# A two-branch attention layer on eight cores: another opening on VectorE, a fourth place for weights, a finer order of matmuls

## The chip, the cores and the metric

The kernel runs on the 8 cores of one Trainium2 chip. The metric is the device time of one execution in microseconds (us), which is that of the slowest core. Each core computes two of the 16 blocks of 128 rows of the output; nothing is exchanged between cores. Engines: TensorE (PE, its weight loads PEld), VectorE (DVE), ScalarE (ACT), GpSimd (POOL), SyncE (SP, which here only issues DMAs).

## The reference

One layer on 2048 rows of width 1024. Everything is computed from the normed rows `h`.

```python
def hybrid_layer(x, w_in, b_in, sinks, rel_bias, w_br_a, w_br_b, w_out, g_pre, g_post):
    h = rms_norm(x, g_pre)
    z = jnp.einsum('bsd,dp->bsp', h, w_in) + b_in
    qa, ka, va, ga, qf, kf, vf, gf, fz, ma, mb = split_columns(z)
    ya = swa_sink_attention(...) * jax.nn.silu(ga)      # window of two chunks, 8 heads
    log_f = jax.nn.log_sigmoid(fz)
    yb = forgetting_attention(..., log_f) * jax.nn.silu(gf)  # causal, over all 2048 rows, 8 heads
    merged = (jax.nn.sigmoid(ma) * jnp.einsum('bsw,wd->bsd', ya, w_br_a)
              + jax.nn.sigmoid(mb) * jnp.einsum('bsw,wd->bsd', yb, w_br_b))
    out = jnp.einsum('bsd,de->bse', merged, w_out)
    return x + rms_norm(out, g_post)
```

## The kernel before

Each core keeps keys and values of all 16 blocks (it computes them itself) and queries, gates and outputs of its own two. A float32 product is made of three float16 products: each operand is split into a high and a low part, and high x high, high x low and low x high are summed in PSUM. So each panel of 128 weight columns is loaded in float32, its high part is written by ScalarE or GpSimd, its low part by VectorE or GpSimd ("split" of a panel), and a "job" of 24 matmuls (8 slices of the depth x 3) uses it.

The object `Schedule` writes one list of steps; each engine walks the list and does its part of each step, in that order, with semaphores between them. The stages:

- **Opening** (0 to about 45 us). x tiles 0 and 1 (own blocks) come transposed. ScalarE squares a tile by halves (step `columns`), VectorE reduces the squares over the depth slices (L1248), TensorE sums over partitions with a matrix of ones (job `ss`, L1472), ScalarE takes the root, VectorE the reciprocal and the product with x times the norm weight (`norm`, L1276); x times the norm weight (`x_gain`) is made by GpSimd (L867, L875). ScalarE and VectorE then write the high and low part of `h_own`. Value panels v0 to v3 and key panels k0 to k3 are split meanwhile. The first value jobs run in passes of 8 matmuls, high parts first. From tile 2 on, the scale comes from rows that are squared in natural order (`sq`), and is broadcast by a matmul of ones with a diagonal (L1482). A small matmul `rel` (L1679) builds the table of relative positions; TensorE waits for the DMA of its operand there, ahead of the first key job.
- **Values and keys** of tiles 3 to 15 (to about 220 us), nearly all TensorE, with the query jobs between them.
- **Own keys, values, gates** (`ka`, `va`, `gate`, to about 235 us). The jobs of this stage use weight panels in a ring of 3 places, `w_ring`; a panel is split when its place comes free. ScalarE and VectorE copy `va` out (L1210, L1213), and gate job 0 uses the bank of the second `va` job.
- **Attention** (to 345 us): 8 heads after one another, in a hand-written order `ORDER`, with gate jobs (`gate`, `mg`) as filling between its steps. `YT` transposes the result of a pair of heads, `y`, `y_hi`, `y_lo` make it an operand.
- **Tail**: branch jobs `br` 0 to 7 (L1496), merged by VectorE and ScalarE, and output products `out` (L1661), then the norm of the rows and four stores.

SyncE issues every DMA in program order on one queue and itself waits where a buffer must be free. Its list starts with x tile 0 and the constants, the value panels, tile 1, then k0, k1 and rows, `rel`, tiles of piece 2, panel k2, tiles of piece 3 and panel k3 (the last two are `w_stage` transfers 6 and 7).

## Time and profile before

| what | us |
|---|---|
| time before, median of 3 runs | 392.81 (392.8 to 394.83) |
| the profiled execution | 395.53 |
| its slowest span (core 3) | 393.8 |
| spans of the other seven cores | 390.0 to 392.6 |
| TensorE busy on core 3 | 367.6 (93%) |
| VectorE, ScalarE, GpSimd busy | 260.2, 210.7, 88.5 |

A timeline row gives the start and length of a group of like instructions, and in brackets how long the engine had been idle and what ended that. With TensorE at 93% the idle stretches of TensorE, and not the busy shares of the others, show where time can be had. The granted clock is 1.00 at 2.4 GHz and 0.50 at 1.2 GHz.

### The profile page before, as it was taken

The page shows a single profiled execution, that of the slowest core. Times are in us where ns is not written, and L with a number is a line of the kernel's source. Part 1 is how long each engine was busy: PE and PEld are TensorE (multiplying, and loading weights), DVE is VectorE, ACT ScalarE, POOL GpSimd, SP SyncE. Part 2 cuts the span into 40 slices and gives each one's busy share as a digit, 9 for nine tenths or more (in the row PEclk, how much of TensorE's full clock was granted, in tenths as well). Part 3 has the DMA queues.
Part 4 walks back from the last instruction along what each step waited for, and adds up shares of the span by engine and source line. Part 5 has one row for each costly group of instructions (what it writes and reads, how often), then busy time and mean ns, then how long its engine had stood idle before and what let it go on. Part 6 is the DMA issues. An engine that isn't in the chain of part 4 may idle for free.

```text
span 393.8 us, 8162 instructions; the slowest of 8 cores (390.0 to 393.8 us)
## 1 busy us (share of the span) xinstructions
PE 367.6 (93%) x3101; PEld 284.3 (72%) x3101; DVE 260.2 (66%) x658; ACT 210.7 (54%) x447; POOL 88.5 (22%) x101
## 2 busy tenths in 40 slices
PE   1599799999999999999999899999999999899994
PEld 1478588556886468874588778888898888786651
DVE  2866866338463635453327477998899898677775
ACT  3575662725553453523335365676687668374623
POOL 3388300400431130402020014412222212100000
PEclk9999899999999999999999999999999999999998
DMA  7998976251246131110130545876755538857002
GB/s 178 309 331 270 251 252 218 55 213 55 105 163 226 43 109 54 55 55 0 37 45 13 151 123 209 240 205 192 215 153 176 178 92 263 277 188 284 7 0 107
DMA packets 18063, 59.99 MB, mean 152 GB/s; under 512 B 1994, under 2 KB 3434, under 8 KB 18026
## 3 DMA queue, kind: packets, MB, share of 16 engines
q1 hardware_dynamic: 18026, 59.48, 48.2%
q8 instruction: 25, 0.41, 0.5%
q14 instruction: 12, 0.10, 0.1%
HBM read 58.19 MB, written 1.28 MB: 151 GB/s over the span
## 4 chain that ended last, share of the span: by engine, by line
PE 70%; DMA 10%; DVE 9%; ACT 5%; issue 3%; SPq 2%; POOL 1%; DVEq 0%
PE bank L1523 33%; PE bank L1516 19%; DMA w_stage<-w_p 8%; PE bank L1496 5%; PE bank L1661 4%; PE bank L1598 3%; PE bank L1646 3%; DMA x_stage<-x_tiles 3%; DVE w_ring L1240 2%; DVE scores_odd L1359 1%; DVE probs_t L1395 1%; PE bank L1623 1%; ACT w_ring L1061 1%; PE bank L1482 1%; PE bank L1625 1%
## 5 line engine op out<-in xcount | busy, mean ns | idle before, releaser
L1523 PE MATMUL bank<-h_own,w_ring 128*128 128x256 f16 (+1 forms) x792 | 93.0, 274 | 1.6 <-issue 1.6
L1523 PEld LDWEIGHTS bank<-h_own,w_ring 128*128 128x128 f16 x792 | 76.3, 98 | 12.5 <-issue 1.7
L1516 PE MATMUL bank<-wv,h_chunks 128*128 128x260 f16 x672 | 78.3, 277 | 0.2 <-DVE h_chunks L1303 0.2
L1516 PEld LDWEIGHTS bank<-wv,h_chunks 128*128 128x128 f16 x672 | 66.4, 99 | 11.0 <-issue 0.4
L1523 PE MATMUL bank<-h_chunks,wk 128*128 128x512 f16 (+1 forms) x384 | 74.1, 352 | 0.0
L1523 PEld LDWEIGHTS bank<-h_chunks,wk 128*128 128x128 f16 x384 | 37.5, 98 | 33.9
L1240 DVE SCALAR_TENSOR_TENSOR w_ring<-w_stage,w_ring 128x1024 f16<-128x1024 f32 x42 | 51.7, 1231 | 7.4 <-ACT w_ring L1061 6.1
L1182 DVE SCALAR_TENSOR_TENSOR keys<-bank,bias,keys 64x512 f16<-64x512 f32 (+1 forms) x40 | 25.7, 643 | 45.4 <-ACT keys L988 44.9
L988 ACT ACTIVATE keys<-bank,bias 64x512 f16<-64x512 f32 (+1 forms) x40 | 23.8, 596 | 46.2 <-PE bank L1523 45.9
L918 POOL TENSOR_SCALAR w_ring<-w_stage 128x1024 f16<-128x1024 f32 x19 | 20.8, 1095 | 87.3 <-PE bank L1523 82.5
L1124 ACT ACTIVATE probs_t<-bank 128x512 f16<-128x512 f32 x40 | 23.6, 589 | 24.9 <-PE bank L1646 24.9
L981 ACT ACTIVATE values<-bank 128x256 f16<-128x256 f32 x32 | 12.2, 381 | 31.8 <-PE bank L1516 31.6
L1395 DVE SCALAR_TENSOR_TENSOR probs_t<-bank,probs_t 128x512 f16<-128x512 f32 x40 | 26.9, 683 | 2.9 <-ACT probs_t L1124 2.9
L897 POOL TENSOR_TENSOR h_chunks<-x_stage,h_chunks 128x2048 f16<-128x2048 f32 x5 | 20.4, 4073 | 34.1 <-ACT h_chunks L1081 34.1
L1289 DVE SCALAR_TENSOR_TENSOR x_stage<-x_stage,data,bank 128x256 f32<-128x256 f32 (+1 forms) x64 | 24.7, 457 | 0.1
L1061 ACT ACTIVATE w_ring<-w_stage 128x1024 f16<-128x1024 f32 x23 | 24.2, 1053 | 0.7 <-DMA w_stage<-w_p 0.4
L1170 DVE SCALAR_TENSOR_TENSOR forget_z<-bank,data 128x4 f32<-128x4 f32 x32 | 5.2, 163 | 29.0 <-ACT values L981 28.7
L1496 PE MATMUL bank<-y_t,w_ring 128*128 128x256 f16 x192 | 21.9, 273 | 0.6 <-DVE y_t L1427 0.6
L1598 PE MATMUL bank<-keys,q 128*128 128x128 f16 (+3 forms) x112 | 21.6, 296 | 0.4 <-DVE peak L1359 0.3
L906 POOL COPY q<-q 64x256 f16<-64x256 f16 x16 | 6.3, 395 | 68.5 <-ACT q L995 41.8
L1661 PE MATMUL bank<-w_out,merged 128*128 128x512 f16 x96 | 21.7, 379 | 0.0
L1496 PEld LDWEIGHTS bank<-y_t,w_ring 128*128 128x128 f16 x192 | 18.7, 98 | 4.1 <-ACT merge_gates L1017 0.8
(174 smaller groups left out, 558.9 us busy)
## 6 DMA issues: line engine op xcount, KB each, us to landing
w_stage<-w_p SPq DMA_DIRECT2D x44, 512.0 KB, 4.7
x_stage<-x_tiles SPq DMA_DIRECT2D x16, 512.0 KB, 6.0
c_row<-forget_c SPq DMA_DIRECT2D x8, 576.0 KB, 4.5
x_rows_early<-x_natural SPq DMA_DIRECT2D x8, 512.0 KB, 7.0
w_out_stage<-w_p SPq DMA_DIRECT2D x8, 512.0 KB, 5.9
x_rows<-x_natural SPq DMA_DIRECT2D x7, 512.0 KB, 8.0
c_row<-forget_c SPq DMA_DIRECT2D x8, 448.0 KB, 4.5
w_stage_early<-w_v SPq DMA_DIRECT2D x2, 520.0 KB, 9.0
```

Of the source, the lines that this page charges most:

```text
L988: ins = act.activation(k_st[rows, 2 * i + odd, cols], src[rows, 0:cols.stop - cols.start], ACT.Identity, bias=bias(b32, "kf", i, rows))
L1061: act.activation(w_parts(panel)[0], w_in_stage(panel), ACT.Copy, scale=SC_W).then_inc(w_hi, 1)
L1124: act.activation(pt[:, v % RING, 0, 0:n], tp[t % 2][:, 0:n], ACT.Copy, scale=SC_P).then_inc(pt_hi, 1)
L1182: ins = dve.scalar_tensor_tensor(out=k_st[other, 2 * i + odd, cols], in0=src[rows, 0:cols.stop - cols.start], scalar=bias(b32, "kf", i, ro ...
L1240: dve.scalar_tensor_tensor(out=w_parts(panel)[1], in0=w_in_stage(panel), scalar=SC_W, in1=w_parts(panel)[0], op0=ALU.mult, op1=ALU.subtrac ...
L1289: dve.scalar_tensor_tensor(out=x_k, in0=x_k, scalar=data[:, D_G + k:D_G + k + 1], in1=inverse, op0=ALU.mult, op1=ALU.mult).then_inc(normed ...
L1395: dve.scalar_tensor_tensor(out=pt[:, v % RING, 1, 0:n], in0=tp[t % 2][:, 0:n], scalar=SC_P, in1=pt[:, v % RING, 0, 0:n], op0=ALU.mult, op1 ...
L1496: ins = pe.matmul(dst[:, br * OWN:(br + 1) * OWN], w[a][:, br * PAIRS + k, :], y_t[:, b, br, k, :], start=i == 0, stop=i == len(todo) - 1)
L1516: ins = pe.matmul(dst[:, 0:2 * VP], h_of(c, a)[:, k, t * P:(t + 1) * P], wv16[:, b, k, 2 * g * VP:2 * (g + 1) * VP], **flags)
L1523: ins = pe.matmul(dst[:, 0:n_cols], w[a][:, k, :], h_of(c, b)[:, k, 0:n_cols], **flags)
L1598: ins = pe.matmul(to, q16[:, 1, part, h, cols], k_st[:, h, s0 * P:(s0 + b - a) * P], start=part == 0, stop=part == 1 and not mask)
L1661: ins = pe.matmul(out_bank[t][half][:, :], m16[:, a, k, t * P:(t + 1) * P], w_out16[:, k, b, half * D // 2:(half + 1) * D // 2], start=k = ...
```

## The change

1. **Opening.** The constants (`data`: norm weight, biases) get a DMA of their own behind the two halves of tile 0. VectorE adds halves of the squares (a TENSOR_TENSOR of 128x256) where it reduced them, and TensorE sums two slices per half, 4 matmuls of ones where there were 2. `x_gain` is made by VectorE, in two instructions per tile. The high part of v1 is made by GpSimd, that of v0 by ScalarE behind the root. The passes of the first value jobs are split by panel where a panel is late (`PASSES`): matmuls of 130 columns, 16 for 8. TensorE does 8 matmuls of ones at its start and 6 behind the first sums, into bank 7, that nobody reads.
2. **DMA order.** Tiles of piece 2, then panels k2 and k3, then `rel`, then rows; the tiles of piece 3 follow the rows. Of w_out's panels 2 are loaded at the last `bias` step where there were 4, and `x_own` and `g_post` are loaded in the tail.
3. **A fourth place** `w_spare` for weight panels, from the last `sq` step on (it lies where `x_rows` was). One split moves ahead of job `ka`, one behind `bias` of head 0.
4. **Half jobs.** Step `first` does the first half of a job. Twelve matmuls of `mg` 0,7 stand ahead of the last product with values, twelve of `mg` 1,7 ahead of the last `YT`, and 18 of `br` 0 (pairs 0 to 2) ahead of the wait for the last `y_lo`.
5. **End.** In the last two output steps the halves of block 1 are finished one after the other, and VectorE's last instructions interleave the two blocks.

```diff
@@ opening and DMA order @@
-        self.pool_hi = [st[1] for st in self.steps[first:] if st[0] == "split" and st[1][0] in ("gate", "mg")]
+        self.pool_hi = [("v", 1)] + [st[1] for st in self.steps[first:] if st[0] == "split" and st[1][0] in ("gate", "mg")]
...
             load_x(0)
+            sp.dma_start(data[:, :], data_c).then_inc(consts_loaded, 16)
             load_w(0)
...
             load_rows(EARLY_X + 1)
+            load_x(2)
+            load_w(6)
+            load_w(7)
             sp.dma_start(rel[:, :], rel_c).then_inc(rel_loaded, 16)
...
-                    elif st[0] == "split" and plan.stage_no[st[1]] + WST >= EARLY:
+                    elif st[0] == "split" and plan.stage_no[st[1]] + WST >= 8:
                         load_w(plan.stage_no[st[1]] + WST)
-                    elif st[0] == "hilo" and st[1] + 2 < len(PIECES):
+                    elif st[0] == "hilo" and 4 <= st[1] + 2 < len(PIECES):
                         load_x(st[1] + 2)
                     elif st[0] == "sq":
                         load_rows(tiles_before(st[1]) + st[2] + 2)
+                        if st == ("sq", 2, 1):
+                            load_x(3)
...
-                        dve.tensor_reduce(x_sums[:, p, half, :], x_square[:, k_half(half), :].rearrange("p k n -> p n k"),
-                                          AX.X, ALU.add).then_inc(columns_summed, 1)
+                        squares = x_square[:, k_half(half), :]
+                        dve.tensor_tensor(x_sums[:, half, :, :], squares[:, 0:KT // 4, :], squares[:, KT // 4:KT // 2, :],
+                                          ALU.add).then_inc(columns_summed, 1)
+                    dve.wait_ge(consts_loaded, 16)
+                    for half in range(2):
+                        gain = data[:, D_G + half * KT // 2:D_G + (half + 1) * KT // 2]
+                        ins = dve.tensor_tensor(x_gain[:, p, k_half(half), :], xs[:, p, 0, k_half(half), :],
+                                                gain.unsqueeze(2).to_broadcast([P, KT // 2, P]), ALU.mult)
+                    ins.then_inc(x_gained, 1)
...
+            def keep_busy(n):
+                for _ in range(n):
+                    pe.matmul(bank[7][:, 0:P], ones[:, :], ones[:, :], start=True, stop=True)
+
+            keep_busy(8)
...
+                if st == ("norm", 0):
+                    keep_busy(6)
@@ the fourth place @@
+        for p in self.ring:
+            if RING not in taken and self.steps.index(("split", p)) > last_square:
+                taken[RING] = None
+            r = min(taken, key=lambda q: -1 if taken[q] is None else taken[q])
+            self.place_of[p], self.freed_by[p] = r, taken[r]
...
-        own_jobs(2 + FILL_FIRST)
+        split_ahead()
+        own_jobs(2 + FILL_FIRST, split_later=1)
...
+                    if (kind, h, g) == ("bias", 0, 1):
+                        split_ahead()
@@ half jobs @@
+                    if (kind, h, g) == ("PV", H - 1, SWA):
+                        add(("first", last[1]))
...
+                            add(("job", last[1]))
                             self.jobs.append(todo.pop(0))
+                            add(("first", last[2]))
+                        elif kind == "y":
+                            self.jobs.append(todo.pop(0))
+                            add(("job", last[2]))
+                            add(("first", ("br", 0)))
...
+                    todo = [(k, br, a, b) for k in range(PAIRS) for br in range(2) for a, b in ((0, 0), (0, 1), (1, 0))]
+                    at = begun.get(j, 0)
+                    end = len(todo) if to_end else (PAIRS - 1) * 6
+                    pe.wait_ge(y_lo_done, PAIRS if to_end else PAIRS - 1)
@@ loads of the tail @@
-                        for k in range(WST_OUT):
+                        for k in range(WST_OUT // 2):
                             load_w_out(k)
-                        sp.dma_start(x_nat[:, :, :], x_own.rearrange("(t p) d -> p t d", p=P)).then_inc(tail_loaded, 16)
-                        sp.dma_start(g_row[:, :], g_post).then_inc(tail_loaded, 16)
```

SyncE's DMAs from k0 to the row loads that wait for a square, before:

```order
L771 DMA w_stage_early<-w_p 128x1024
L761 DMA x_rows_early<-x_natural 128x1024
L771 DMA w_stage_slots<-w_p 128x1024
L761 DMA x_rows<-x_natural 128x1024
L798 DMA rel<-rel 32x328
L755 DMA x_stage<-x_tiles 128x1024 x2
L771 DMA w_stage<-w_p 128x1024
L755 DMA x_stage<-x_tiles 128x1024 x2
L771 DMA w_stage<-w_p 128x1024
L761 DMA x_rows_early<-x_natural 128x1024
L761 DMA x_rows<-x_natural 128x1024
```

and with the change:

```order
L803 DMA w_stage_early<-w_p 128x1024
L793 DMA x_rows_early<-x_natural 128x1024
L803 DMA w_stage_slots<-w_p 128x1024
L793 DMA x_rows<-x_natural 128x1024
L787 DMA x_stage<-x_tiles 128x1024 x2
L803 DMA w_stage<-w_p 128x1024 x2
L834 DMA rel<-rel 32x328
L793 DMA x_rows_early<-x_natural 128x1024
L793 DMA x_rows<-x_natural 128x1024
L787 DMA x_stage<-x_tiles 128x1024 x2
```

`rel`, which stood ahead of piece 2, now stands behind the two `w_stage` loads (k2 and k3), and piece 3 (the second `x_tiles x2`) behind the rows.

VectorE from the last key jobs to the second `va` job (`values_swa_f` is its first instruction of each `va` job, `w_ring` the low part of a panel), before:

```order
L1182 SCALAR_TENSOR_TENSOR keys<-bank,bias_52,keys 64x256 x4
L1203 SCALAR_TENSOR_TENSOR keys_swa<-bank,bias_52,keys_swa 64x256
L1203 SCALAR_TENSOR_TENSOR keys_swa<-bank,bias_52,keys_swa 64x128
L1203 SCALAR_TENSOR_TENSOR keys_swa<-bank,bias_52,keys_swa 64x256
L1203 SCALAR_TENSOR_TENSOR keys_swa<-bank,bias_52,keys_swa 64x128
L1240 SCALAR_TENSOR_TENSOR w_ring<-w_stage,w_ring 128x1024
L1210 TENSOR_TENSOR values_swa_f_100<-bank,bias_52 128x128
L1213 TENSOR_TENSOR values_swa<-values_swa_f_100,values_swa 128x2x64
L1210 TENSOR_TENSOR values_swa_f_100<-bank,bias_52 128x128
```

and with the change:

```order
L1211 SCALAR_TENSOR_TENSOR keys<-bank,bias_52,keys 64x256 x4
L1269 SCALAR_TENSOR_TENSOR w_ring<-w_stage,w_ring 128x1024
L1232 SCALAR_TENSOR_TENSOR keys_swa<-bank,bias_52,keys_swa 64x256
L1232 SCALAR_TENSOR_TENSOR keys_swa<-bank,bias_52,keys_swa 64x128
L1232 SCALAR_TENSOR_TENSOR keys_swa<-bank,bias_52,keys_swa 64x256
L1232 SCALAR_TENSOR_TENSOR keys_swa<-bank,bias_52,keys_swa 64x128
L1239 TENSOR_TENSOR values_swa_f_101<-bank,bias_52 128x128
L1242 TENSOR_TENSOR values_swa<-values_swa_f_101,values_swa 128x2x64
L1239 TENSOR_TENSOR values_swa_f_101<-bank,bias_52 128x128
```

The low part of a panel moved from between `keys_swa` and `va` to ahead of `keys_swa`.

TensorE from the last products with values (`values_swa`) to the first output product (`h_own,w_ring` are the gate jobs, `y_t` the branch jobs), before:

```order
L1623 MATMUL bank<-values_swa,probs_t 128x128
L1625 MATMUL bank<-values_swa,probs_t 128x64
L1623 MATMUL bank<-values_swa,probs_t 128x128
L1625 MATMUL bank<-values_swa,probs_t 128x64
L1523 MATMUL bank<-h_own,w_ring 128x256 x24
L1651 MATMUL bank<-ident,y_natural 128x128 x4
L1523 MATMUL bank<-h_own,w_ring 128x256 x24
L1496 MATMUL bank<-y_t,w_ring 128x256 x72
L1661 MATMUL bank<-w_out_113,merged 128x512 x12
L1496 MATMUL bank<-y_t,w_ring 128x256 x24
```

and with the change, from the same product on (ahead of it 12 matmuls of the gate job have run, at a place further up, behind the last product of group 3):

```order
L1681 MATMUL bank<-values_swa,probs_t 128x128
L1683 MATMUL bank<-values_swa,probs_t 128x64
L1592 MATMUL bank<-h_own,w_ring 128x256 x24
L1709 MATMUL bank<-ident,y_natural 128x128 x4
L1592 MATMUL bank<-h_own,w_ring 128x256 x12
L1560 MATMUL bank<-y_t,w_spare 128x256 x24
L1560 MATMUL bank<-y_t,w_ring 128x256 x48
L1719 MATMUL bank<-w_out_114,merged 128x512 x12
```

The gate job that ran behind the last `YT` now runs half ahead of it, and the 24 matmuls of the first branch job use `w_spare`.

## Rows read from the trace of the kernel before

**Rows 1.** The spans of all cores: core, span, mean granted TensorE clock:
```profile
core 1: 392.6 us, clock 0.998
...
core 3: 393.8 us, clock 0.992
```

**Rows 2.** Timeline, core 3, opening: start, us, engine, line, operation, count [idle <-releaser]:
```profile
7.07 1.90 POOL L867 TENSOR_TENSOR x_gain<-x_stage 128x1024 f32<-128x1024 f32 x1 [5.65 <-DMA x_stage<-x_first]
7.45 0.67 SPq L761 DMA_DIRECT2D x_rows<-x_natural  x1
7.68 1.03 DVE L1248 TENSOR_REDUCE x_sums<-x_square 128x128 f32<-128x512 f32 x1 [1.78 <-ACT x_square L1030]
8.16 0.64 SPq L798 DMA_DIRECT2D rel<-rel  x1
...
13.64 3.65 PE L1533 MATMUL bank<-wv,h_own 128*128 128x260 f16 x16 [4.07 <-ACT h_own L1067]
```

**Rows 3.** Core 3 after the opening: TensorE, then VectorE timeline:
```profile
28.21 0.60 PE L1482 MATMUL bank<-diagonal,ones 128*128 128x256 f32 x2
28.73 0.70 PE L1679 MATMUL bank<-rel 32*8 32x320 f32 x2
...
44.87 0.67 PE L1482 MATMUL bank<-diagonal,ones 128*128 128x256 f32 x2 [1.88 <-DVE diagonal L1265]
45.38 7.15 PE L1516 MATMUL bank<-wv,h_chunks 128*128 128x260 f16 x48
...
26.61 1.21 DVE L1265 TENSOR_SCALAR diagonal<-ident,rms 128x128 f32<-128x128 f32 x2
```

**Rows 4.** DMA issues: out<-in, queue, operation, count, KB, us to landing:
```profile
x_rows<-x_natural SPq DMA_DIRECT2D x1, 512.0 KB, 16.0
rel<-rel SPq DMA_DIRECT2D x1, 41.0 KB, 15.5
```

**Rows 5.** ScalarE timeline of core 3, the last two key panels:
```profile
28.03 1.06 ACT L1061 ACTIVATE wk<-w_stage 128x1024 f16<-128x1024 f32 x1 [1.38 <-DMA w_stage<-w_p]
...
33.48 1.06 ACT L1061 ACTIVATE wk<-w_stage 128x1024 f16<-128x1024 f32 x1 [4.12 <-DMA w_stage<-w_p]
```

**Rows 6.** Core 1: ScalarE timeline, then TensorE timeline:
```profile
28.60 1.06 ACT L1061 ACTIVATE wk<-w_stage 128x1024 f16<-128x1024 f32 x1 [2.08 <-DMA w_stage<-w_p]
...
33.01 1.06 ACT L1061 ACTIVATE wk<-w_stage 128x1024 f16<-128x1024 f32 x1 [3.08 <-DMA w_stage<-w_p]
...
44.91 5.26 PE L1516 MATMUL bank<-wv,h_chunks 128*128 128x260 f16 x46
```

**Rows 7.** TensorE of core 3 in stretches of 4 us: busy, granted clock:
```profile
44.00:48.00 4.00, 3.13 (x17) 0.75 0.94 287
48.00:52.00 4.00, 4.00 (x32) 0.83 0.97 303
```

**Rows 8.** Core 3 between keys and attention: TensorE, then VectorE timeline:
```profile
224.94 5.40 PE L1523 MATMUL bank<-h_own,w_ring 128*128 128x256 f16 x48 [1.57 <-issue]
...
222.43 1.23 DVE L1240 SCALAR_TENSOR_TENSOR w_ring<-w_stage,w_ring 128x1024 f16<-128x1024 f32 x1
...
224.56 0.28 DVE L1210 TENSOR_TENSOR values_swa_f<-bank,bias 128x128 f32<-128x128 f32 x1
```

**Rows 9.** Core 3, last head and first branch products: TensorE timeline:
```profile
339.30 0.23 PE L1623 MATMUL bank<-values,probs_t 128*128 128x128 f16 x1 [1.07 <-DVE probs_t L1395]
...
346.16 8.02 PE L1496 MATMUL bank<-y_t,w_ring 128*128 128x256 f16 x72 [0.58 <-DVE y_t L1427]
354.02 2.75 PE L1661 MATMUL bank<-w_out,merged 128*128 128x512 f16 x12
```

**Rows 10.** The same stretch: ScalarE, then VectorE timeline:
```profile
341.13 1.06 ACT L1061 ACTIVATE w_ring<-w_stage 128x1024 f16<-128x1024 f32 x1 [0.44 <-DMA w_stage<-w_p]
...
353.04 0.43 DVE L1232 SCALAR_TENSOR_TENSOR merged<-merged_f,merged 128x256 f16<-128x256 f32 x1 [0.48 <-ACT merged L1095]
```

**Rows 11.** Core 3, end of the program: VectorE timeline:
```profile
385.68 1.33 DVE L1438 TENSOR_TENSOR result_rows<-bank,g_post 128x512 f32<-128x512 f32 x2
```

More of the change, by code:

```diff
@@ L240, in __init__ @@
         split(("v", 3))
-        add(("high", ("v", 0, 1)))
-        add(("low_h", ("v", 0, 1)))
+        for _ in range(3):
+            add(("pass", ("v", 0, 1)))
         add(("norm", 1))
```

254 lines of the change are left out of this document (138 added, 116 removed), and 3 rows, old and new, of the table PASSES.

## The prediction

> **What bounds the kernel now.** I read the spans first [rows 1]: the profiled execution took 395.53 us, its slowest core, core 3, 393.8, and 1.73 lie outside the span. Core 1 follows with 392.6, and core 3's mean clock is lower. Then I set TensorE's busy time (367.6 us) against the span: 26 us are idle, so the kernel is bound by TensorE, and only these idle stretches and the clock can give time. In the TensorE timelines I looked for the idle time in brackets. The largest piece is the opening: TensorE's first passes start at 13.64, with 4.07 of wait just ahead [rows 2]. Then 1.88 before the sums at 44.87 [rows 3], 1.57 before the gate jobs at 224.94 [rows 8], 1.07 and 0.58 in the last head and at the first branch job [rows 9]; the rest lies at the very end, behind the last matmul. For each I looked at what came last there.
>
> **What sets the opening is not its first chain.** SyncE's queue is worked off in order: the rows issued at 7.45 landed 16.0 later, at 23.45, and `rel`, issued at 8.16, 15.5 later, at 23.66 [rows 2, 4]. Key panels k2 and k3 reach ScalarE at 28.03 and 33.48, right at their landing [rows 5]. k3 is also what the wait of 1.88 hangs on: behind it ScalarE and VectorE do the key copies and scales that end in the diagonal. From k3 to the sums it is 44.87 - 33.48 = 11.39.
>
> **The first chain.** The change starts the first passes earlier: no GpSimd product of 1.90 ahead of `norm`, an addition for a reduction of 1.03 [rows 2]. VectorE gains as much as it takes: 2 products of 128x512 per tile, 0.67 each by the like instruction [rows 11], 2.7 in all, plus four additions, against four reductions, 4.1. I take 1.7 to 2 us earlier. The matmuls that nobody reads cost at most 0.3 each at 2.4 GHz (two of 256 columns took 0.60 [rows 3]) and twice that at 1.2: six fill at most 3.6 of the 4.07 idle. What they can give is the clock: 16 matmuls of 260 columns took 3.65 [rows 2], 228 ns each, where 46 took 5.26, 114 ns each [rows 6]; at the higher clock those 16 would save 1.8. But TensorE cannot use all this. Ahead of the first key job it does the sums of tile 2 (28.21), whose diagonal VectorE made at 26.61 to 27.82 [rows 3] from the rows that landed at 23.45. The change does not bring these rows earlier (at most the 0.1 us by which nothing else is moved ahead of them), so TensorE comes to job `rel` at 27.6 to 28.2 either way, after a pause instead of without one. I cost the whole first chain at 0.
>
> **The DMA order gives and takes.** `rel` goes from ahead of piece 2 to behind k3, and piece 3 behind that. Between k2 and k3 lay three transfers of 512 KB (two of piece 3 and k3): 5.45 us on core 3, 4.41 on core 1 [rows 5, 6], so 1.8 and 1.5 each. k3 now comes one transfer behind k2: 28.03 - 0.1 + 1.8 = 29.75 on core 3, 28.60 - 0.1 + 1.5 = 30.0 on core 1, over 3 us earlier, and by 11.39 it would allow the sums at about 41.2: the wait of 1.88 goes. But the operand of `rel` lands behind k3. It landed 0.2 behind the transfer ahead of it [rows 2, 4]; with its 41 KB I take 0.4: **30.15 on core 3, 30.4 on core 1**. TensorE stands there from about 28.2, and the key jobs are queued behind it on TensorE: a new wait of some 2 us. From job `rel` to the value stream it is 45.38 - 28.73 - 1.88 = 14.8 on core 3 with the wait taken out, with about 0.15 more of small waits, which I take out too: 14.6. So the stream starts at 44.8 on core 3 (before 45.38: -0.6) and at 45.0 on core 1 (before 44.91 [rows 6]: 0). Bounds for this item: -0.6 on both and +0.6 on the slowest.
>
> **The clock.** On core 3 the granted clock after the wait of 1.88 was 0.75 and 0.83 [rows 7], and 48 matmuls took 7.15 [rows 3] where 46 took 5.26 on core 1, 5.5 for 48: 1.7 lost, on that core alone. Without that wait it goes: -1.7 on core 3, 0 on core 1. Whether the new wait brings it back on some core is the second case below.
>
> **Fourth place and earlier splits.** The second `va` job's bank is copied out by VectorE at 224.56, which had been held by a low part of a panel at 222.43, 1.23 long [rows 8]; the gate jobs waited 1.57 for the bank. With that instruction ahead of `keys_swa`, where the jobs before cover it, the copy comes 1.23 earlier, and 0.3 more comes from a gate job less in the row before the first scores: -1.5, bounds -1.2 (the split alone) and -1.85. If the cover fails, the 1.23 comes back.
>
> **Half jobs.** Twelve matmuls stand in each of the waits of 1.07 and 0.58 [rows 9]; twelve are about 1.4 us by 114 ns, so both waits are filled: -1.65. What is late next is the first output product: it started at 354.02, when VectorE's low part of `merged` had ended at 353.04 + 0.43 = 353.47 [rows 9, 10]. TensorE would come at 352.4, and the chain to 353.47 starts at `y_t`, which the fill does not move. So 354.02 - 353.47 = 0.55 is the gain, less some 0.15 for the interleaved branch order: -0.4. Of this stretch two things are unknown. ScalarE's wait of 0.44 for a panel at 341.13 [rows 10] may go too, which moves the chain (then up to -1.65). w_out's third panel, no longer loaded beforehand, now is issued in the tail behind two 512 KB transfers and lands near its first use; at 1.8 each for transfers and 1.06 for its high part it can be late by up to 1, so the bound is +0.6.
>
> **End.** VectorE works without a break from 385.68, 1.33 for two products [rows 11]; a reordering of the same instructions gives 0, within 0.2.
>
> **Sum.** Core 3: 393.8 - 0.6 - 1.7 - 1.5 - 0.4 = 389.6. Core 1: 392.6 + 0 - 1.5 - 0.4 = 390.7, now the slowest, with 1.73 outside 392.4, 3.1 under the profiled 395.53. Of this, 1.2 is core 3's excess over core 1 in this one execution, which stands 2.7 above the median; a median run does not have it to lose. So the median gets 392.81 - 1.9 = **390.9**. A measurement here tells about 0.5% from no change, 1.96 us: faster is below 390.85, slower above 394.8.
>
> **Rivals.** **(B) The clock falls after the wait at `rel`.** Before, TensorE was busy through 28.73; now it stands still before the sums of tile 2 and again for 2 us before `rel`, longer than the 1.88 after which core 3's clock fell [rows 3, 7]. For it: that row. Against: core 1 had a like wait there (its stream ran at full pace [rows 6]). Price 1.7, with 390.9: 392.6, no measurable change. The Trainium skill ("TensorE: Matmul & The Clock Gate", section "HAM oscillation — how this bites in real kernels") says that a wait for DMA between bursts of matmuls sends the clock back, and that the burst behind starts cold; by that rule the change's added matmuls warm a clock that `rel` gives away again, and case B would be the likeliest. One core of two here agrees.
>
> **(C) `rel` does not bind.** Its 41 KB could land ahead of k3, or k2 and k3 earlier than I think. Then TensorE goes on at 28.2 and a whole wait of 1.88 goes, on core 1 too, where I put the item at 0: 390.9 - 1.9 = 389.0. Against: `rel` kept its place in the queue in the trace before [rows 4]. The Trainium skill ("DMA: Bandwidth & Descriptors", section "Queues, rings and completion order") says that completion is not first in, first out for one issuing engine; by it C would be open, but here the later transfer landed last.
>
> **(D) Slower.** `rel` lands later still. It is paid one for one by TensorE. From 30.4 it takes 1.9 more (two more transfers' time ahead of it, as between k2 and k3 before) to give 392.8, no gain at all; with the clock of case B lost too, 0.2 more is enough. At the worst landing I can build, 31.6 with the clock lost, it is 390.9 + 1.2 + 1.7 = 393.8; with w_out's third panel late by 1 as well, 394.8 and beyond. **That the change doesn't do what it says** also stands: the matmuls that nobody reads may not lift the clock of the first passes. That costs nothing, since those 1.8 us lie ahead of a wait.
>
> **Chances.** Forecast 0.43 (its own range 390.0 to 392.0), B 0.26 (392.6), C 0.17 (389.0), D 0.09 (393.8, half of it past 394.8), and 0.05 for what I don't see. The forecast's case lies on both sides of 390.85: faster 0.22 + 0.17 + 0.01 = 0.40, same 0.21 + 0.26 + 0.04 = 0.51, slower 0.05 + 0.04 = 0.09. The range takes in C and B with their bounds: 388.8 to 393.5.
>
> **What would show it.** First passes at about 11.8, with most of them at the higher clock. TensorE idle, released by the DMA of `rel`, until 30.1 to 30.4; k3 at ScalarE at 29.8 to 30; the stream start at 44.8 to 45.0 without the 1.88. The granted clock from 26 to 36 decides between the forecast and B, the landing of `rel` between it, C and D. At the gate jobs an idle of under 0.4 for 1.57. In the tail no 1.07 and no 0.58, but a wait ahead of the first or second output product, released by VectorE's `merged` or by w_out. The prediction is wrong if the idle time at 28 to 30 is missing, if the first chain moves the stream start by itself, or if the tail's chain to `merged` moves as a whole.

## The result and the profile after

| | kernel before | kernel after |
|---|---|---|
| median, us (12 runs each) | 392.94 (lowest 392.49) | 397.28 (lowest 395.05) |
| ratio to the kernel before, 95% interval | 1 | **1.0094** [1.0071, 1.0118] |
| profiled execution, us | 395.53 | 395.93 |
| its slowest span | 393.8 (core 3) | 394.2 (core 7) |

The change makes the kernel 0.94% slower, 3.7 us of 392.9, where 1.9 less was forecast. The two profiled executions lie 0.4 apart, far less than the medians, since the one of before was 2.6 above its median and that of after 1.3 below. So the two traces show where the time goes, and the timed runs how much. In some later comparisons the cores had long stretches with a granted clock of 0.81, the kernel before too, and of these runs only the traces are used.

The slowest core of the profile after is core 7, which was the fastest before (390.0). Spans of the kernel after, of all eight cores, in us, with the mean granted clock, of the same cores as in [rows 1] and of core 7:

```profile
core 1: 391.7 us, clock 0.992
...
core 3: 392.9 us, clock 0.989
...
core 7: 394.2 us, clock 0.983
```

Its TensorE timeline up to the second piece of values (start, length, engine, line, operation, tiles, count, idle time before and its releaser; [rows 2, 3] answer to it). Six matmuls of ones stand there as x12, since a float32 matmul leaves two records:

```profile
6.66 1.50 PE L1504 MATMUL bank<-ones 128*128 128x128 f32 x12
10.87 0.63 PE L1617 MATMUL bank<-wv,h_own 128*128 128x130 f16 x8 [2.71 <-ACT h_own L1096]
...
26.75 0.67 PE L1543 MATMUL bank<-diagonal,ones 128*128 128x256 f32 x2
29.35 1.23 PE L1737 MATMUL bank<-rel 32*8 32x320 f32 x2 [1.93 <-DMA rel<-rel]
30.51 13.36 PE L1619 MATMUL bank<-h_own,wk 128*128 128x256 f16 x96
...
46.80 5.48 PE L1585 MATMUL bank<-wv,h_chunks 128*128 128x260 f16 x48
```

The first passes start at 10.87 (before: 12.80 on this core, 13.64 on core 3). TensorE is done with the sums of tile 2 at 27.4, stands still for 1.93 until `rel` lands, and the sums of the next piece follow without a wait, as forecast. But the 96 matmuls of the first key jobs take 13.36; on all eight cores of the kernel before they took 10.65. The granted clock in four stretches of core 7 (us, TensorE busy and instructions, granted clock, DMA share, GB/s) tells why:

```profile
12.00:15.00 3.00, 2.71 (x17) 0.53 0.92 284
27.00:30.00 3.00, 1.07 (x4) 0.88 1.00 336
30.00:33.00 3.00, 3.00 (x14) 0.50 1.03 359
33.00:36.00 3.00, 3.00 (x16) 0.50 0.79 283
```

The first is that of the first passes (below). Directly behind the standstill TensorE runs at 1.2 GHz (0.50) for some 6 us. So it went on six of the eight cores: the key jobs took 11.81 to 13.36 on cores 1 and 3 to 7, and 10.65 on cores 0 and 2. On core 2 the wait was as long (2.23), and the clock stayed:

```profile
30.00:33.00 3.00, 3.00 (x30) 1.00 0.94 333
33.00:36.00 3.00, 3.00 (x30) 1.00 1.01 335
```

ScalarE's timeline shows k2 and k3 (what was 28.03 and 33.48 in [rows 5]), and the DMA issues show `rel`, issued at 11.16 and landed 18.1 later ([rows 4]):

```profile
27.76 1.06 ACT L1090 ACTIVATE wk<-w_stage 128x1024 f16<-128x1024 f32 x1 [2.10 <-DMA w_stage<-w_p]
...
29.13 1.06 ACT L1090 ACTIVATE wk<-w_stage 128x1024 f16<-128x1024 f32 x1
```

```profile
rel<-rel SPq DMA_DIRECT2D x1, 41.0 KB, 18.1
```

The second half of the loss is in the tail. TensorE's timeline of core 7, from the last `YT` to the end (before: [rows 9]):

```profile
342.50 2.78 PE L1560 MATMUL bank<-y_t,w_spare 128*128 128x256 f16 x24
346.15 5.40 PE L1560 MATMUL bank<-y_t,w_ring 128*128 128x256 f16 x48 [0.87 <-DVE w_ring L1269]
351.65 2.75 PE L1719 MATMUL bank<-w_out,merged 128*128 128x512 f16 x12
354.24 2.78 PE L1560 MATMUL bank<-y_t,w_ring 128*128 128x256 f16 x24
358.96 2.75 PE L1719 MATMUL bank<-w_out,merged 128*128 128x512 f16 x12 [1.94 <-DVE merged L1261]
...
384.40 4.04 PE L1719 MATMUL bank<-w_out,merged 128*128 128x512 f16 x18 [0.56 <-DVE merged L1261]
```

The waits of 1.07 and 0.58 that core 3 had before are gone. There are three new ones: 0.87 for a low part of a branch panel, 1.94 ahead of the second output product and 0.56 ahead of the last ones, both for `merged`. ScalarE, then VectorE, show what `merged` hung on (before: [rows 10]):

```profile
354.47 1.06 ACT L1090 ACTIVATE w_out<-w_out_stage 128x1024 f16<-128x1024 f32 x1 [2.47 <-DMA w_out_stage<-w_p]
```

```profile
355.56 1.23 DVE L1269 SCALAR_TENSOR_TENSOR w_out<-w_out_stage,w_out 128x1024 f16<-128x1024 f32 x1 [2.30 <-ACT w_out L1090]
356.70 0.74 DVE L1254 SCALAR_TENSOR_TENSOR branch_products<-merge_gates,bank 128x256 f32<-128x256 f32 x2
...
358.39 0.42 DVE L1261 SCALAR_TENSOR_TENSOR merged<-merged_f,merged 128x256 f16<-128x256 f32 x1 [0.48 <-ACT merged L1124]
```

And SyncE's queue (start, length, engine, line, operation, tiles, count) shows why that panel came late:

```profile
345.92 1.64 SPq L803 DMA_DIRECT2D w_stage<-w_p  x2
347.61 2.30 SPq L810 DMA_DIRECT2D w_out_stage<-w_p  x4
...
353.65 0.58 SPq L847 DMA_DIRECT2D x_own<-x_own  x1
```

The third panel of w_out was issued at 347.61, behind two branch panels, and ScalarE could begin its high part at 354.47. Its place in the buffer had been free all the time: SyncE works in program order and came to it only after the branch panels, which wait for places in the ring. From 335 to 340 us the mean busy share of the DMA engines was 0.01. VectorE's low part of the panel (355.56) stands in VectorE's list ahead of the products that make `merged` of the second step, so TensorE waited for a panel that it needed only one product later. VectorE then works with hardly a pause to the end and never makes it good.

Between these two the gain is there: the wait ahead of the gate jobs, 1.57 in [rows 8], is 0.31.

```profile
223.44 2.78 PE L1592 MATMUL bank<-h_own,w_spare 128*128 128x256 f16 x24 [0.31 <-issue]
```

From five points of TensorE's timeline on two cores (start of `rel`, of the sums of the next piece, of the first scores, of the last `YT`, end of the last matmul, us) the balance can be read:

| | rel | sums | scores | YT | end | span |
|---|---|---|---|---|---|---|
| core 7 before | 29.61 | 43.59 | 227.24 | 338.87 | 384.18 | 390.0 |
| core 7 after | 29.35 | 46.36 | 228.68 | 340.75 | 388.44 | 394.2 |
| core 3 before | 28.73 | 44.87 | 230.18 | 342.36 | 388.02 | 393.8 |
| core 3 after | 29.08 | 44.49 | 226.80 | 339.41 | 387.11 | 392.9 |

Core 7 loses 2.8 up to the sums (it had no wait there before, and from `rel` to the sums it takes 17.0 where the cores that keep the clock take 13.8), wins 1.33 up to the scores, as every core does (183.64 before, without core 3, and 182.31 after), loses 0.4 in the attention (111.6 to 112.5 on the eight cores before, 111.0 to 112.8 after), and 2.4 in the tail (45.3 before, 47.7 after). Core 3 wins back the clock it had lost before at 45 us, and loses in the tail all the same. The time is that of the slowest of eight, and with a fall of the clock on most of them the slowest is nearly always one that has it: in 11 of the 12 timed executions the slowest core has a mean granted clock of 0.980 to 0.986, where the kernel before has 0.992 to 0.998 in its trace.

### The profile page after: what moved, and what is told of

Same layout as the page of the kernel before. It is cut to its first block, busy times and chain, and to the rows that moved or that the text cites. A ratio compares the mean times of both kernels' runs of the same rounds, so it can differ in the third digit from the quotient of the medians.

```text
span 394.2 us, 8302 instructions; the slowest of 8 cores (389.7 to 394.2 us)
## 1 busy us (share of the span) xinstructions
PE 374.1 (95%) x3169; PEld 290.5 (74%) x3169; DVE 260.9 (66%) x662; ACT 209.2 (53%) x445; POOL 90.6 (23%) x100
## 3 DMA queue, kind: packets, MB, share of 16 engines
HBM read 58.23 MB, written 1.28 MB: 151 GB/s over the span
## 4 chain that ended last, share of the span: by engine, by line
PE 68%; DVE 15%; DMA 6%; issue 4%; ACT 3%; SPq 3%; DVEq 0%; ACTq 0%
PE bank L1592 36%; PE bank L1585 19%; DMA rel<-rel 5%; PE bank L1619 3%; DVE probs_t L1433 3%; PE bank L1704 3%; PE bank L1656 2%; DMA w_out_stage<-w_p 2%; DVE w_ring L1269 2%; DVE scores_odd L1397 1%; SPq L803 1%; ACT w_ring L1090 1%; DVE branch_products L1254 1%; DVE w_out L1269 1%; PE bank L1681 1%
## 5 line engine op out<-in xcount | busy, mean ns | idle before, releaser
L1585 PE MATMUL bank<-wv,h_chunks 128*128 128x260 f16 x672 | 76.6, 274 | 0.0
L1592 PE MATMUL bank<-h_own,w_ring 128*128 128x256 f16 (+1 forms) x648 | 76.6, 275 | 0.0
L1592 PEld LDWEIGHTS bank<-h_own,w_ring 128*128 128x128 f16 x648 | 62.5, 98 | 9.3
L1211 DVE SCALAR_TENSOR_TENSOR keys<-bank,bias,keys 64x512 f16<-64x512 f32 (+1 forms) x40 | 25.7, 643 | 46.9 <-ACT keys L1019 46.4
L1269 DVE SCALAR_TENSOR_TENSOR w_ring<-w_stage,w_ring 128x1024 f16<-128x1024 f32 x34 | 41.7, 1225 | 5.2 <-ACT w_ring L1090 4.3
L949 POOL TENSOR_SCALAR w_ring<-w_stage 128x1024 f16<-128x1024 f32 x15 | 17.8, 1185 | 25.4 <-DMA w_stage<-w_p 14.9
L1090 ACT ACTIVATE w_ring<-w_stage 128x1024 f16<-128x1024 f32 x19 | 20.0, 1052 | 0.3
L1719 PEld LDWEIGHTS bank<-w_out,merged 128*128 128x128 f16 x96 | 9.1, 98 | 13.4 <-issue 3.9
L1560 PE MATMUL bank<-y_t,w_ring 128*128 128x256 f16 x144 | 16.5, 272 | 0.9 <-DVE w_ring L1269 0.9
```

The costliest lines, as they stand in the source:

```text
L1090: act.activation(w_parts(panel)[0], w_in_stage(panel), ACT.Copy, scale=SC_W).then_inc(w_hi, 1)
L1211: ins = dve.scalar_tensor_tensor(out=k_st[other, 2 * i + odd, cols], in0=src[rows, 0:cols.stop - cols.start], scalar=bias(b32, "kf", i, ro ...
L1269: dve.scalar_tensor_tensor(out=w_parts(panel)[1], in0=w_in_stage(panel), scalar=SC_W, in1=w_parts(panel)[0], op0=ALU.mult, op1=ALU.subtrac ...
L1585: ins = pe.matmul(dst[:, 0:2 * VP], h_of(c, a)[:, k, t * P:(t + 1) * P], wv16[:, b, k, 2 * g * VP:2 * (g + 1) * VP], **flags)
L1592: ins = pe.matmul(dst[:, 0:n_cols], w[a][:, k, :], h_of(c, b)[:, k, 0:n_cols], **flags)
L1719: ins = pe.matmul(out_bank[t][half][:, :], m16[:, a, k, t * P:(t + 1) * P], w_out16[:, k, b, half * D // 2:(half + 1) * D // 2], start=k = ...
```

## The experiments

Ratios are to the kernel before, from five or more rounds; 0.001 is 0.39 us. The changed kernel has 1.0094. Six kernels were run twice; each has both expectations, and the ratio of its second run.

### rel's DMA back in its place

```diff
+            sp.dma_start(rel[:, :], rel_c).then_inc(rel_loaded, 16)
             load_x(2)
             load_w(6)
             load_w(7)
-            sp.dma_start(rel[:, :], rel_c).then_inc(rel_loaded, 16)
```

> The changed kernel with one edit: the DMA of rel goes back ahead of the tiles of piece 2, where it stood before. In the changed kernel TensorE waits 1.6 to 2.2 us at job rel on every core, and on five cores the 96 matmuls behind it take 11.8 to 13.4 us for 10.65. Theory 1 (rel costs its wait and the clock): no wait at rel, it runs at about 27.5, the key jobs take 10.65 on every core, the value stream starts at about 42.0 on every core (43.9 to 46.8 now): 3 to 3.5 us less than the changed kernel's 396.6 (1.0094 times 392.9), so 393.3, about the kernel before. Theory 2 (the clock falls for another reason, such as the earlier pauses of the opening): the wait goes, but the key jobs stay slow on several cores, 395. Theory 3 (the lost time is in the tail alone, and something else binds the slowest core): below 1 us less.

> The same kernel as e_rel (rel's DMA ahead of piece 2), since there all cores ran with the granted clock at 0.81 for long stretches, which hides a few us. What e_rel's trace did show: no granted clock of 0.50 behind 27 us on any core. Theory 1 (the wait and the clock behind it are the cost of rel's place): key jobs in 10.65 on every core, value stream at about 42, 393.3, a ratio of 1.001 to the kernel before where the changed kernel has 1.0094. Rival (something else binds the slowest core): above 1.006.

Measured (rel_again): **0.9994** [0.9973, 1.0015], 3.9 us less than the changed kernel. Its slowest core:

```profile
26.73 0.67 PE L1543 MATMUL bank<-diagonal,ones 128*128 128x256 f32 x2
27.33 0.70 PE L1737 MATMUL bank<-rel 32*8 32x320 f32 x2
27.96 10.65 PE L1619 MATMUL bank<-h_own,wk 128*128 128x256 f16 x96
```

No wait at `rel`, key jobs of 10.65 on every core. Theory 1 holds, slightly larger than expected; theory 2 falls, for no core has a granted clock under 1.00 between 27 and 48 us. On all eight cores there is a wait of 0.4 to 1.4 ahead of the sums of the next piece.

In the tail, where this kernel still has the late panel, the clock does fall, on cores 0, 3 and 7. Core 7, its timeline and its granted clock (us, TensorE busy and instructions, granted clock, DMA share, GB/s):

```profile
355.72 4.20 PE L1719 MATMUL bank<-w_out,merged 128*128 128x512 f16 x12 [2.42 <-DVE merged L1261]
```

```profile
357.00:360.00 3.00, 3.00 (x9) 0.50 1.01 329
```

The output product behind the wait for `merged` takes 4.20 for 2.75. This wait is 1.6 to 3.2 long here, 0.95 to 1.94 in the trace of the changed kernel, which shows no such fall.

### The same wait, with TensorE kept busy

```diff
                 elif st[0] == "rel":
+                    for _ in range(10):
+                        pe.matmul(sc[0][:, 0:P], ones[:, :], ones[:, :], start=True, stop=True)
                     pe.wait_ge(rel_loaded, 16)
```

> The changed kernel with one edit: ahead of the wait for rel, TensorE does 10 matmuls of ones that nobody reads, into the bank that rel writes next; the landing of rel is not touched. Theory 1 (it is the standstill before rel that lets the clock fall): rel still starts at 28.7 to 29.7, but the 96 matmuls behind it take 10.65 on every core: the slowest core wins 1.2 to 2.7, about 2, so 394.6. Rival (the clock falls whatever TensorE does there, or falls for the pauses before): the same 11.8 to 13.4 as now, 396.6. Together with the run that moves rel it splits the cost of rel into wait and clock.

> The same kernel as e_warm (TensorE kept busy ahead of the wait for rel). e_warm's trace showed no granted clock of 0.50 behind 27 us on any core, but 20 matmul records there took 2.8 us, more than the wait, so rel started up to 0.6 us later. Theory 1 (the standstill lets the clock fall): key jobs in 10.65 on every core, rel at 29.5 to 30, ratio 1.005, 394.9. Rival (the clock falls all the same): ratio 1.009 or more.

Measured (warm_again): **1.0032** [1.0011, 1.0053], 2.4 us less. Its core 0:

```profile
27.91 2.39 PE L1737 MATMUL bank<-ones 128*128 128x128 f32 x20
30.23 0.70 PE L1739 MATMUL bank<-rel 32*8 32x320 f32 x2
30.87 10.65 PE L1619 MATMUL bank<-h_own,wk 128*128 128x256 f16 x96
```

`rel` starts later than in the changed kernel (29.2 to 30.2 on the eight cores), and the key jobs take 10.65 on all of them. So of the 3.9 us that rel's place costs, some 2.4 are the clock and 1.5 the wait itself; the two ratios differ by little more than their intervals. The traces agree: the sums of the next piece start at 46.4 on the slowest core of the changed kernel, at 44.0 here and at 43.6 with `rel` in its place. That the standstill is what brings the fall is shown here by taking it away and leaving the landing. In the tail the clock falls on three cores here too (0, 2 and 3), behind waits for `merged` of 2.3 to 3.0.

### The 14 matmuls that nobody reads, taken out

```diff
-            keep_busy(8)
...
-                if st == ("norm", 0):
-                    keep_busy(6)
```

Out of the changed kernel:

> The changed kernel without the 14 matmuls of ones that nobody reads; rel and w_out as changed. Theory 1 (they have no part in it; the standstill of 2 us before rel is enough): the granted clock still falls to 0.50 behind rel on most cores, key jobs of 11.8 to 13.4, ratio 1.009. Rival (they raise the clock early and so open the way for the second fall; without them the opening shows no fall): key jobs of 10.65, ratio 1.003.

> The same kernel as after_nobusy, whose trace showed the granted clock at 0.50 to 0.65 behind rel on seven of eight cores without any of the 14 matmuls. Theory: they have no part in the loss, ratio 1.007 to 1.011. Rival: 1.005 or less.

Measured (after_nobusy_again): **1.0093** [1.0067, 1.0119]. The clock fell behind `rel` on four cores (key jobs of 12.17 to 13.39), one of them the slowest, core 7, which loses it in the tail once more. The 14 matmuls have no part in the loss. Out of the kernel with both repairs (both_again, below), where they could show a gain:

> The kernel both_again (ratio 0.9927) without the 14 matmuls of ones that nobody reads. In both_again the granted clock still was 0.50 to 0.67 from 12 to 15 us on five of eight cores, right where the first passes run, since TensorE stands still for some 3 us between these matmuls and the first passes. Theory 1 (they buy nothing, as the opening is set by the rows' landing and by k3): the same time within 0.3%, ratio 0.990 to 0.996. Rival (the warm clock shortens the passes on the way to the key jobs): job rel and the value stream start 1 to 1.8 us later, ratio 0.996 to 0.998.

Measured: **0.9945** [0.9927, 0.9963] beside 0.9927; the intervals overlap. Job `rel` stands at 26.5 to 27.6 with them out and at 26.5 to 28.3 with them in, so the rival falls. They do not hold the clock up for the first passes either. Granted clock of both_again, core 6:

```profile
12.00:15.00 3.00, 2.89 (x23) 0.56 0.99 310
15.00:18.00 3.00, 2.95 (x35) 0.87 1.05 316
```

and of both_nobusy, core 1:

```profile
12.00:15.00 3.00, 2.95 (x18) 1.00 0.93 289
15.00:18.00 3.00, 2.95 (x40) 1.00 0.95 343
```

In both_again TensorE stands still for 0.9 to 3.9 us between these matmuls and the first passes, and the clock falls there again on five of eight cores, behind pauses of 2.1 to 3.9. A version with 16 for the 6 closes that pause:

> The kernel both_again with 16 instead of 6 matmuls of ones behind the first sums, which fills the pause of 3 to 4 us ahead of the first passes. Theory 1 (the first passes run at the higher clock on every core, but the opening is set by the rows' landing and by k3): no granted clock of 0.5 at 12 to 18 us, the sums of the next piece at 41.0 to 42.6 as before, ratio 0.9927 within 0.2%. Rival: TensorE reaches rel up to 1 us earlier and the time falls by that, ratio 0.990; or the added matmuls stand in the way of the first passes and it takes 0.3 us more.

Of this run only the trace is used. It shows 1.00 from 9 to 18 us on all eight cores, and `rel` at 26.7 to 27.9, no earlier than without. The clock of the first passes costs nothing that can be seen: behind them TensorE waits 0.7 to 0.9 for `h_own` on every core, and 0.5 to 1.0 for the diagonal of tile 2 on four.

### w_out's panels, x_own and g_post loaded as before

```diff
                     elif st[0] == "split" and st[1][0] == "wout":
-                        if st[1][1] < WST_OUT // 2:
-                            load_w_out(st[1][1] + WST_OUT // 2)
-                        if st[1][1] == WST_OUT // 2:
-                            sp.dma_start(x_nat[:, :, :], x_own.rearrange("(t p) d -> p t d", p=P)).then_inc(tail_loaded, 16)
-                            sp.dma_start(g_row[:, :], g_post).then_inc(tail_loaded, 16)
                         load_w_out(st[1][1] + WST_OUT)
...
-                        for k in range(WST_OUT // 2):
+                        for k in range(WST_OUT):
                             load_w_out(k)
+                        sp.dma_start(x_nat[:, :, :], x_own.rearrange("(t p) d -> p t d", p=P)).then_inc(tail_loaded, 16)
+                        sp.dma_start(g_row[:, :], g_post).then_inc(tail_loaded, 16)
```

> The changed kernel with one edit: all four first panels of w_out, x_own and g_post are loaded behind the last bias step again, as in the kernel before. In the changed kernel the third panel was issued at 347.6 and ScalarE's high part of it waited until 354.47; VectorE's low part of it (355.56) stands ahead of merged(1), and TensorE waits 1.94 before the second output product and 0.56 before the last ones. Theory 1: both waits go, 2.5 us less than the changed kernel's 396.6, so 394.1. Theory 2 (VectorE binds the tail anyway, since it works nearly without a break): the waits move to other output products, under 1 us less, 395.8 or more.

> The same kernel as e_wout (w_out's panels, x_own and g_post as in the kernel before). Theory 1 (the late third panel costs what TensorE waits for merged): ratio 1.003, 394.1. Rival (VectorE binds the tail anyway): ratio above 1.007.

Measured (wout_again): **1.0006** [0.9985, 1.0028], 3.5 us less, more than expected. From the last `YT` to the end TensorE takes 45.3 to 46.1 for 46.7 to 47.7. That is up to 2.4, and the time falls by 3.5. The rest may be the clock. In wout_again, both_again, both_xlate_again, both_nohalf, both_nobusy and both_split0, which load the four panels early, the granted clock is 1.00 on every core from 48 to 378 us. Of the kernels with the late panel, rel_again, warm_again and after_nobusy_again show a fall between 353 and 366 us, each on its slowest core too. That the timed executions of the changed kernel had it is likely but not shown. Theory 2 falls, but the clock behind `rel` falls on six cores as in the changed kernel.

### Both repairs

> The changed kernel with both edits: rel ahead of piece 2, and w_out's four panels, x_own and g_post loaded as before. Theory 1 (the two losses are all that went wrong, and they add): 396.6 - 3.3 - 2.5 = 390.8, faster than the kernel before by 2.1, which is what the other parts of the change bring. Rival (the other parts bring nothing or cost): 392.5 to 394.

> The same kernel as e_both. Theory 1 (the two losses add): ratio 0.995, 390.8. Rival (the rest of the change brings nothing): ratio 0.999 or more.

Measured (both_again): **0.9927** [0.9902, 0.9951], 6.6 us less than the changed kernel and 2.9 less than the kernel before. The two repairs by themselves brought 3.9 and 3.5; together they nearly add, and the rest of the change is worth something.

Then x_own and g_post left in the tail, where the change has them, and only the four panels loaded early:

> The kernel both_again, but x_own and g_post stay in the tail as in the changed kernel; only the four first panels of w_out are loaded behind the last bias step. Theory 1 (only the panels count: in the changed kernel x_own and g_post were issued at 353.7, behind the panel that was waited for): no wait of 0.9 to 3 ahead of the second output product, ratio 0.9927 within 0.2%. Rival (x_own and g_post, 1.5 MB, push w_out's later panels back): the waits for merged come back at a later product, ratio 0.996 or more.

> The same kernel as both_xlate, whose trace showed no wait ahead of the second output product and none ahead of the last ones (0.26 in both_again). Theory: ratio 0.990 to 0.993, at least as fast as both_again's 0.9927. Rival: 1.5 MB more in the tail cost, 0.995 or more.

Measured (both_xlate_again): **0.9889** [0.9863, 0.9915], the lowest ratio of all and lower than either expectation: 1.1% faster than the kernel before, and faster than the changed kernel by 2%. Its slowest cores, the spans of all eight lying within 0.9 us:

```profile
core 4: 387.4 us, clock 0.992
...
core 6: 387.4 us, clock 0.992
```

So it is the late panels alone that cost; the 1.5 MB of x_own and g_post do no harm in the tail, where they follow the panel that is waited for ([0.9863, 0.9915] beside [0.9902, 0.9951]). The intervals overlap, so that it is faster than both_again is not shown. Its tail on core 4:

```profile
346.94 2.75 PE L1717 MATMUL bank<-w_out,merged 128*128 128x512 f16 x12
349.52 2.78 PE L1558 MATMUL bank<-y_t,w_ring 128*128 128x256 f16 x24
352.14 2.75 PE L1717 MATMUL bank<-w_out,merged 128*128 128x512 f16 x12
...
377.29 4.05 PE L1717 MATMUL bank<-w_out,merged 128*128 128x512 f16 x18 [0.26 <-DVE merged L1259]
```

No wait ahead of the second output product. The one at the end is 0.26 for 0.56. The wait of 0.87 for the branch panel stands here too; the run without half jobs, next, tells what it is.

### The half jobs taken out of the kernel with both repairs

```diff
-                elif st[0] == "first":
-                    project(st[1], to_end=False)
```

> The kernel both_again without the half jobs: each job of mg 0,7, mg 1,7 and br 0 is done whole, at the place where its second half stands. Prediction's theory: the waits of about 1.1 at the last head and 0.2 to 1.2 at y_t come back, but the output products are set by VectorE's merged, so it costs 0.4 to 1.0: ratio 0.994 to 0.995. Rival 1 (TensorE's whole filled time counts): 1.65, ratio 0.997. Rival 2 (nothing: TensorE waits 0.87 to 1.2 for the second branch panel in both_again anyway, and this wait shrinks by as much): ratio 0.9927.

Measured: **0.9930** [0.9905, 0.9955] beside 0.9927. Rival 2: nothing. Core 2 of this kernel has the old waits again,

```profile
333.61 0.23 PE L1678 MATMUL bank<-values,probs_t 128*128 128x128 f16 x1 [1.07 <-DVE probs_t L1430]
...
340.92 2.78 PE L1557 MATMUL bank<-y_t,w_spare 128*128 128x256 f16 x24 [1.04 <-DVE y_t L1462]
```

and the wait of 0.87 to 1.2 for the second branch panel is gone in exchange. What comes behind is set by VectorE's and ScalarE's chain from `y_t` and the panels' splits.

### The split behind the first bias, moved ahead of the attention

```diff
-        own_jobs(2 + FILL_FIRST, split_later=1)
+        own_jobs(2 + FILL_FIRST)
...
-                    if (kind, h, g) == ("bias", 0, 1):
-                        split_ahead()
```

> The kernel both_again with one edit: the split that stands behind the first bias of head 0 stands behind the last gate job ahead of the attention instead, all else in its order. In both_again TensorE waits 0.3 to 1.0 in all between 248 and 258 for probs_t of head 1, with VectorE's low part of a panel for w_spare just ahead, which the kernel before had not. Theory 1 (that split's place makes these waits): they go, and 0.3 of wait at the first scores comes back: ratio 0.991 to 0.992. Rival (w_spare's next low parts stand there whatever the first one's place): no change, 0.9927 within 0.2%.

Measured: **0.9957** [0.9934, 0.9979], neither what theory 1 nor what the rival said, and not better. The waits at 248 to 255, none to 1.4 us on a core, go, and one of 0.28 to 1.03 at 228 to 229 comes back, but the way from the first scores to the last `YT` takes 111.6 to 112.5, in the range of both_again (111.0 to 112.4). So these waits are no loss that can be had: something later takes their place. What it is was not tried.

### Only the DMA order, in the kernel before

```diff
             sp.dma_start(rel[:, :], rel_c).then_inc(rel_loaded, 16)
+            load_x(2)
+            load_w(6)
+            load_w(7)
...
-                    elif st[0] == "split" and plan.stage_no[st[1]] + WST >= EARLY:
+                    elif st[0] == "split" and plan.stage_no[st[1]] + WST >= 8:
...
-                    elif st[0] == "hilo" and st[1] + 2 < len(PIECES):
+                    elif st[0] == "hilo" and 4 <= st[1] + 2 < len(PIECES):
...
                         load_rows(tiles_before(st[1]) + st[2] + 2)
+                        if st == ("sq", 2, 1):
+                            load_x(3)
```

> The kernel before with one edit: behind rel (which keeps its place), panels k2 and k3 are loaded right behind piece 2, and piece 3 behind the rows of tile 5, as in the change. Theory: k3 is at ScalarE by 30, TensorE's wait of 1.3 to 1.9 ahead of the sums of the next piece goes on the six cores that have it, and a clock that falls there stays up: 1.3 to 1.9 us less, ratio 0.995 to 0.997. Rival (the tiles of piece 3, later now, take the panel's place as what is waited for): no change, ratio 1.000.

Measured: **0.9975** [0.9958, 0.9992], 1.0 us less, slightly less of a gain than expected. Its slowest core, core 3:

```profile
29.63 0.70 PE L1684 MATMUL bank<-rel 32*8 32x320 f32 x2
30.26 10.65 PE L1541 MATMUL bank<-h_own,wk 128*128 128x256 f16 x96
40.75 2.82 PE L1521 MATMUL bank<-wv,h_chunks 128*128 128x260 f16 x24
43.41 0.60 PE L1487 MATMUL bank<-diagonal,ones 128*128 128x256 f32 x2
```

The wait ahead of the sums is gone on every core (13.8 from `rel` to the sums; before, 14.0 to 17.1). With `rel` in its place this part of the change pays. Beside rel_again it also prices the new first chain: TensorE comes to `rel` at 27.0 to 29.9 with the old one and at 26.4 to 27.7 with the new one, but the sums start at 40.8 to 43.7 and at 41.4 to 43.6. What the chain wins is waited away ahead of the sums.

The fourth place was not run by itself; what is known of it is the 1.33 between the sums and the first scores in the traces.

## Why the prediction was wrong

The forecast was 390.9 with a range of 388.8 to 393.5; by the ratio the time is 392.94 x 1.0094 = 396.6. Two steps failed. One is the clock behind the wait at `rel`: the forecast kept it at 0 and case B priced it at 1.7, and it cost 2.4. The other is the tail term, -0.4 with the third panel of w_out late by at most 1: it cost 3.5. Together that is 2.4 + 3.5 + 0.4 = 6.3, near the 5.7 by which the forecast missed. Without both faults the kernel takes 0.9927 x 392.94 = 390.1. Point by point:

- **Where the time lies, and the first chain at 0**: the cost was right, two of its steps were not. First passes at 10.9 to 11.6 (forecast 11.8), the matmuls that nobody reads worth nothing that can be measured. But the diagonal of tile 2 was ready at 25.8 on core 3 and not at 27.8 as before, so TensorE was through the sums of tile 2 at 26.5 to 28.1 on the eight cores (forecast 27.6 to 28.2 whatever the chain); the chain cost nothing because `rel`, or in rel_again k3, came later still. And that most of the first passes would run at the higher clock was wrong: from 12 to 15 us the granted clock was 0.50 to 0.66 on seven of eight cores.
- **rel lands behind k3, and TensorE waits**: right in kind, 1 us off in time. On core 3 it started at 29.08 (forecast 30.15) after a wait of 2.17 (forecast some 2), on core 1 at 28.98 (30.4). The row of k2, 28.03, from which I counted, had itself moved: k2 was at ScalarE by 27.52 and k3 by 28.89 on core 3. The 11.39 from k3 to the sums was too short as well, which nothing in the changed kernel shows, as `rel` hides it: in rel_again it is 12.9 on core 3, with 0.83 of wait in front of the sums.
- **The value stream starts at 44.8 and 45.0**: it started at 44.92 and 44.86, but by two errors that cancel: `rel` 1.1 to 1.4 us earlier, and the key jobs 1.2 to 1.7 longer. That a number came out is no proof of its steps.
- **The clock does not fall (the forecast), or falls at 1.7 (B)**: it fell, on six of eight cores. The evidence that I held against B, that core 1 had kept its clock over a like wait, weighed one core of each kind. The trace before has more: six cores waited 1.28 to 1.88 ahead of the sums, and only core 3 lost its clock, so "one core of two" was one of six. It was also the slowest of all. With eight cores and the slowest one counting, a fall that most cores suffer is nearly certain for the time. The price was too small too: 13.36 - 10.65 = 2.7 for the key jobs and 0.5 for `rel` on the slowest core, where I had 1.7 from core 3; over the timed runs it is 2.4. The wait itself was sized well: case C has 1.9 for its absence, and it cost 1.5. The Trainium skill ("TensorE: Matmul & The Clock Gate", section "HAM oscillation — how this bites in real kernels") has it that a wait for DMA between bursts of matmuls lets the next burst start cold; the key jobs here do so on six cores of eight, and keeping TensorE busy undoes it (2.4 us).
- **Fourth place, -1.5**: 1.33 on every core, inside the bounds.
- **Half jobs, -0.4 with bounds of -1.65 and +0.6**: this term failed. The waits went, and the next thing that was late was named (`merged`), but the third panel of w_out was put at 1 us late at most. It was issued behind two branch panels, landed 6.8 us later, and held ScalarE for 2.47; the delay did not stay with the panel but passed through VectorE's list into `merged`. In the tail TensorE lost 1.0 to 1.9 there and 0.56 at the end, and in time 3.5 us, perhaps with a second fall of the clock behind that wait, which the forecast did not consider. The half jobs alone bring nothing (0.9930 without them, 0.9927 with them).
- **End, 0**: from the last matmul to the end of the span it is 5.76 on core 7, before 5.82. Right.
- **Case D**, slower by a late `rel` and the lost clock, with a late panel, had the right parts, and a chance of 0.09. It had them at too late a landing of `rel`, which was not needed: the landing came early and the time was lost all the same. The nearest that the runs come to case C is both_again, where `rel` does not bind: 390.1, where C had 389.0.

## What to carry to other kernels

A small transfer that TensorE waits for early must not be queued behind large ones that are wanted later: here 41 KB behind two tiles and two panels cost 3.9 us, of which only 1.5 were the wait. Price a new standstill of TensorE with the lower clock behind it, on the slowest of all cores and at every place where one is made, and look through all cores for a like wait: one core in six lost its clock before, and six of eight did after. And where a load is made later, follow what stands behind its split in the list of each engine, not only who reads the panel.

## What the runs showed of the hardware

- After a standstill of 1.7 to 2.2 us between bursts the granted clock fell (0.50 to 0.58 from 30 to 33 us) on six of eight cores and not on the others (core 0: 1.59, core 2: 2.23 and no fall); ten matmuls of ones in the gap prevented it on all eight. Behind the waits for `merged` in rel_again it fell on three cores (2.12, 2.42 and 2.95) and not on core 4, which waited 3.22. What decides on a given core stays open.
- A granted clock of 1.00 early in a program proves no full speed; the length of the matmuls does. In both_nobusy it is 1.00 from 12 to 15 us, while TensorE did only 18 instructions in 2.95 us there, and 40 in 2.95 us in the next 3. On its core 1 matmuls of the same form took 162 ns each in the first group and 79 in the last:

```profile
10.90 3.90 PE L1613 MATMUL bank<-wv,h_own 128*128 128x130 f16 x24 [3.48 <-ACT h_own L1093]
...
15.91 3.17 PE L1613 MATMUL bank<-wv,h_own 128*128 128x130 f16 x40
```

- Every core has the same work, but the clock's fall moves the slowest core about: core 7 was the fastest before (390.0) and the slowest after (394.2).
